# Seven products in place of eight in five more column pairs: query, second gate and output projections of a two-block transformer layer

### What does this kernel compute?

```
u = rmsnorm(h, norm_mix_g)
proj = u @ w_in
qa, ka, va, qb, kb, vb, g_low, ob_gate, gate_a, gate_b = split(proj)
ya = sliding_window_attention(qa, ka, va, sinks, rel_bias) @ w_proj_a
yb = (rmsnorm(gated_linear_attention(qb, kb, vb, log_a)) * silu(ob_gate)) @ w_proj_b
merged = sigmoid(gate_a) * ya + sigmoid(gate_b) * yb
h = h + merged @ w_out
z = rmsnorm(h, norm_ffn_g)
h = h + (silu(z @ w_ffn_gate) * (z @ w_ffn_up)) @ w_ffn_down
```

### What was edited?

Seven products in five more column pairs.

Five pairs of neighbouring column blocks are computed with two groups of seven each: one pair of the input projection's blocks 1 and 2 (`QKV`), two pairs of the second gate (`SIG_B`) and two pairs of `w_out` (`OUT`). The plan strings give the order of tiles in a pair: 0 and 1 are plain tiles of the first and second block, S is a group of seven. The activations' sums for the groups come from a new pair of homes in SBUF (`START`, `EARLY`); for `w_in` and `w_out` they are taken from `xT`. Where the output does not add to `x_sb`, a new step `shared_to` writes the extra banks into the output, and `evac` adds the `acc` banks on DVE (then ACT scales, or applies tanh). The pair of blocks 1 and 2 runs interleaved, with `bias_row` after its second tile. The transposes `ya0`, `ya1` share one slot now, and `yb0`, `yb1` another; the slots of the stretch's second half stand 1.55 tiles apart instead of 2; the transposes `u2`, `u3` move behind the second and third tile of the first gate block.

```diff
+QKV = sevens((2,), ("01S0101S000111",), home=START, ring=((0, 1),), sums="dve", lhs="xT")
+SIG_B = sevens((2,), ("01S0101S000111",), home=EARLY, ring=((0, 1),), sums="dve", lhs="xT")
+OUT = sevens((2, 2), ("0011S0011S0011", "01S01S00001111"), home=EARLY, ring=((0, 1), (0, 1)), sums="dve", lhs="xT")
...
-def block_pair(w, k0, kc, c0, needs, turn, plan, group, between={}):
+def block_pair(w, k0, kc, c0, needs, turn, plan, group, between={}, to=None):
...
-            out.append(("shared", c0, part, group))
-            part += 1
+            out.append(("shared_to", b[0], b[1], group) if to else ("shared", c0, part, group))
+            part += 4 if to else 1
...
-            if n % every == 0 and slots:
+            if n >= every * (given + 1) and slots:
                 out += slots.pop(0)
+                given += 1
...
-    S += weave(first[3:], [[T(3, 0)] + ssq(1, 0), [T(3, 1)] + ssq(1, 1), ssq(1, 2), ssq(1, 3) + roots(1)], 1)
+    g = group_of(QKV, 0, 0, DC)
+    S += weave(first[3:], [[T(3, 0)] + ssq(1, 0), [T(3, 1)] + ssq(1, 1) + [("h_sums", g, 0)], ssq(1, 2), ssq(1, 3) + roots(1),
+                           [("h_split", g)]], 1)
     S += [("half_rms",)]
-    S += weave(w(512, 512, "qkva", 512), [[], [], [("bias_row",)]], 1) + w(1024, 512, "qkva", 1024)
+    S += block_pair("w_in", 0, DC, 512, (), 0, QKV["plans"][0], g, {1: [("bias_row",)]}, ("qkva", 512))[0]
...
-    slots += [both("ya0"), both("ya1"), both("yb0"), both("yb1")]
-    S += weave(dense, slots, 2)
+    slots += [both("ya0") + both("ya1"), both("yb0") + both("yb1")]
+    g = group_of(SIG_B, 0, 0, DC)
+    turns = [i for i, s in enumerate(dense) if s[0] == "tile"]
+    half = turns[7 * 8]
+    woven = weave(dense[:half], slots[:28], 2) + weave(dense[half:], slots[28:] + [[("h_sums", g, 0)]], 1.55)
+    last = [i for i, s in enumerate(woven) if s[0] == "tile"][-1]
+    S += woven[:last] + [("h_split", g)] + woven[last:]
+    for j in range(2):
+        S += block_pair("w_in", 0, DC, IN1_GB + 1024 * j, (), 0, SIG_B["plans"][0], g, {}, ("sigB", 1024 * j))[0]
...
-    blocks = [make_block("w_out", 0, DC, 512 * j, 512, "xT", 0, "add", 512 * j, () if j else merged) for j in range(4)]
-    sums_ = into_norm(2, blocks, {(3, 2): 0, (3, 4): 1, (3, 6): 2})
-    S += sums_[:3] + both("merged3") + sums_[3:]
+    one, rest = block_pair("w_out", 0, DC, 0, merged, 0, OUT["plans"][0], g[0], {0: [("h_split", g[0])], 3: both("merged3")})
+    two, more = block_pair("w_out", 0, DC, 1024, (), 0, OUT["plans"][1], g[1],
+                           {1: rest + pieces_of_norm(2, 0), 3: pieces_of_norm(2, 1), 8: both("u0"), 10: both("u1")})
+    S += one + two + pieces_of_norm(2, 2) + pieces_of_norm(2, 3)
...
+                elif s[0] == "shared_to":
+                    v = lambda b, t: own_view(s[1 + b], t)
+                    p5, p6, p7 = (like(s[1], x) for x in (psO[:].rearrange("p i k -> p (i k)"), bank[0][:], bank[1][:]))
+                    dve.wait_ge(p1_copied, at["group"])
+                    after(dve.tensor_tensor(v(1, 1), v(0, 0), p7, ALU.add))
+                    dve.tensor_tensor(v(0, 1), v(1, 1), p6, ALU.add)
+                    after(dve.tensor_tensor(v(1, 0), v(1, 1), p5, ALU.add))
+                    dve.tensor_tensor(v(1, 1), v(0, 1), p5, ALU.add).then_inc(shared_read, 1)
```

More of the change, by code:

```diff
@@ L244, in make_block @@
 def make_block(w, k0, kc, c0, n, lhs, l0, evac, arg=0, needs=(), turn=0):
-    return dict(w=w, k0=k0, kc=kc, c0=c0, n=n, lhs=lhs, l0=l0, evac=evac, arg=arg, needs=needs, norm=NORM_OF.get(w), ahead=0, turn=turn)
+    return dict(w=w, k0=k0, kc=kc, c0=c0, n=n, lhs=lhs, l0=l0, evac=evac, arg=arg, needs=needs, norm=NORM_OF.get(w), ahead=0, turn=turn,
+                own=False)
 def tiles_in(b):
@@ L338, with group_of, with_sums @@
 U_NEEDS = ("u0", "u1", "u2", "u3")
+def group_of(plan, half, turn, kc):
+    first = (CK + turn) % kc
+    assert first + CK * max(plan["n"]) <= kc
+    return dict(n=plan["n"][half], summed=max(plan["n"]), l0=first, home=plan["home"], ring=plan["ring"][half], sums=plan["sums"],
+                lhs=plan["lhs"], clear=None)
+def with_sums(steps, group, units):
+    first = [i for i, s in enumerate(steps) if s[0] == "summed"][0]
+    i = [n for n, s in enumerate(steps[:first]) if s[0] == "tile"][-1]
+    return [("h_sums", group, units)] + steps[:i] + [("h_split", group)] + steps[i:]
 def schedule():
@@ L406, in schedule @@
     up = lambda j: block_steps("w_ffn_up", 0, DC, 512 * j, 512, "xT", 0, "glu", 0)
-    S += out_of_norm(2, make_block(*gate(0, U_NEEDS)))
+    first = make_block(*gate(0, U_NEEDS))
+    S += after_tiles([("tile", first, k) for k in range(8)], {0: roots(2), 1: both("u2"), 2: both("u3")}) + [("evac", first, (0, 1))]
     S += [("x_sums",)] + weave(up(0), [[], [("angles",)], [], [], [("x_split",)]], 1) + [("swiglu_up", 0, 6)]
@@ L505, in number @@
     out, shapes, wrote, seen, apart, sevenths, held = [], {}, {}, {}, set(), {}, {}
-    c = dict(tile=0, lead=0, block=0, unit=0, split=0, hidden=0, seven=0, places=0, group=0, added=0, kept=0, back=0, after=2, relus=0, silus=0, sums=0, squares=0, root=0, gained=0)
+    c = dict(tile=0, lead=0, block=0, unit=0, split=0, hidden=0, seven=0, places=0, group=0, added=0, kept=0, back=0, after=2, relus=0, silus=0, sums=0, squares=0, root=0, gained=0, owned=0)
     ahead = 0
@@ L569, in number @@
             what = s[1]["evac"]
+            at["group"] = c["group"]
+            c["owned"] += 2 * (what == "qkva" and s[1]["own"])
             at["root"] = wrote.get(("root", 1))
@@ L609, in number @@
                 c["split"] += TRANSPOSES[s[1]][6] in ("split", "gain", "halves")
-            at["shared"] = c["group"] if c["after"] < 2 else None
+            at["shared"] = c["group"] if c["after"] < 2 and c["group"] else None
             c["after"] += 1
@@ L1496, in _ @@
                     ac = acc[b % 2]
-                    if what == "ckv":
+                    if s[1]["own"]:
+                        for t in range(NT):
+                            v = own_view(s[1], t)
+                            if what == "sigB":
+                                block_read(act, at["block"], t)
+                                act.activation(v, v, ACT.Tanh, scale=stat[:, 6 + t:7 + t]).then_inc(sig_b_tanh, 1)
+                            else:
+                                act.wait_ge(own_added, at["owned"] + t + 1)
+                                act.activation(v, v, ACT.Copy, scale=over_rms(s[1]["norm"], t)).then_inc(acc_free[b % 2][t], 1)
+                    elif what == "ckv":
                         acc_ready(act, b, 0, last)
@@ L1801, in _ @@
                     pe.wait_ge(a_lo_split, at["sums"])
[L1802 removed]
+                    seven_products(at["tile"], at["seven"], at["group"], LHS[group["lhs"]], group["l0"] + CK * q, [v[:, :, q] for v in (home["hi"], home["lo"])],
                                    (home["b_hi"], home["b_lo"]), B, ((U + 1) // 2, 0, U % 2), q == 0, q == group["n"] - 1, 0)
```

70 lines of the change are left out of this document (49 added, 21 removed).

### What does the profiler show before the change?

One profiled execution on the slowest core, in us unless ns is written; L12 is line 12 of the kernel. 1 busy time (PEld: TensorE's weight loads), 2 busy tenths in 40 slices (PEclk: granted clock), 3 DMA queues, 4 the chain that ended last, 5 costly groups with the idle time before them and its releaser, 6 DMA issues.

```text
span 2526.1 us, 32950 instructions
## 1 busy us (share of the span) xinstructions
PE 2504.1 (99%) x11871; PEld 2103.8 (83%) x11871; DVE 1874.6 (74%) x2154; ACT 1342.5 (53%) x1801; POOL 394.0 (16%) x295
## 2 busy tenths in 40 slices
PE   9999999999999999999999999999999999999998
PEld 7889888888888888888789988888888888888887
DVE  5556554555799988999966766565669889988985
ACT  5445454444555555555555554455556655665564
POOL 1001100112212300212112301031132101210121
PEclk9999999999999999999999999999999999999999
DMA  7645556575656566565656655465465566556664
GB/s 243 201 145 156 168 168 191 191 238 179 225 192 203 188 207 226 193 201 194 227 182 183 182 148 157 149 217 175 158 220 190 194 209 207 198 199 205 211 213 161
DMA packets 252754, 485.98 MB, mean 192 GB/s; under 512 B 15339, under 2 KB 38844, under 8 KB 251468
## 3 DMA queue, kind: packets, MB, share of 16 engines
q1 hardware_dynamic: 248604, 463.99, 57.5%
q0 software_dynamic: 3696, 20.00, 2.1%
q10 hardware_dynamic: 320, 0.20, 0.0%
HBM read 478.86 MB, written 5.27 MB: 192 GB/s over the span
## 4 chain that ended last, share of the span: by engine, by line
PE 93%; DVE 3%; ACT 1%; issue 1%; DMA 0%; POOL 0%; ACTq 0%; DVEq 0%; POOLq 0%
PE acc L1667 73%; PE acc L1693 6%; PE unit L1693 4%; PE unit L1721 3%; PE psO L1693 2%; PE psS L1693 2%; PE psO L1895 1%; DVE w_lo L2023 1%; PE psS L1787 0%; ACT w_hi L1382 0%; PE psS L1861 0%; PE unit L1787 0%; DVE b_sum_lo L2215 0%; DMA w_raw<-in_w_o_cross 0%; POOL rtmp L1176 0%
## 5 line engine op out<-in xcount | busy, mean ns | idle before, releaser
L2023 DVE TENSOR_TENSOR w_lo<-w_raw,w_hi 128x1024 fp32r<-128x1024 f32 (+6 forms) x570 | 690.6, 1223 | 444.8 <-ACT w_hi L1382 439.6
L1382 ACT ACTIVATE w_hi<-w_raw 128x1024 fp32r<-128x1024 f32 (+6 forms) x570 | 573.3, 1016 | 429.1 <-PE acc L1667 401.2
L1667 PE MATMUL acc<-w_hi,xT_hi 128*128 128x512 f32 (+4 forms) x2020 | 783.1, 388 | 2.3 <-DVE xT_lo L2133 1.8
L1667 PE MATMUL acc<-w_lo,xT_hi 128*128 128x512 f32 (+4 forms) x2020 | 772.0, 382 | 0.0
L1667 PE MATMUL acc<-w_hi,xT_lo 128*128 128x512 f32 (+4 forms) x2020 | 771.4, 382 | 0.0
L1667 PEld LDWEIGHTS acc<-w_hi,xT_hi 128*128 128x128 f32 x2020 | 379.4, 188 | 71.3 <-issue 3.0
L1667 PEld LDWEIGHTS acc<-w_lo,xT_hi 128*128 128x128 f32 x2020 | 379.0, 188 | 70.0
L1667 PEld LDWEIGHTS acc<-w_hi,xT_lo 128*128 128x128 f32 x2020 | 379.6, 188 | 66.1 <-issue 0.5
L2054 DVE TENSOR_TENSOR w_lo<-w_raw,w_hi 128x1024 fp32r<-128x1024 f32 (+1 forms) x204 | 294.7, 1483 | 37.5 <-ACT w_hi L1411 36.3
L1411 ACT ACTIVATE w_hi<-w_raw 128x1024 fp32r<-128x1024 f32 (+1 forms) x204 | 200.1, 1018 | 106.6 <-PE acc L1667 92.4
L1667 PE MATMUL acc<-w_hi,hT_hi 128*128 128x512 f32 x632 | 247.3, 391 | 2.1 <-DVE w_lo L2023 1.4
(11 more groups left out here) (506 smaller groups left out, 3389.0 us busy)
## 6 DMA issues: line engine op xcount, KB each, us to landing
w_raw<-in_w_in SPq DMA_DIRECT2D x168, 512.0 KB, 3.7
w_raw<-in_w_down SPq DMA_DIRECT2D x110, 512.0 KB, 4.3
w_raw<-in_w_up SPq DMA_DIRECT2D x100, 512.0 KB, 4.1
w_raw<-in_w_ffn_down SPq DMA_DIRECT2D x76, 512.0 KB, 4.6
w_raw<-in_w_ffn_gate SPq DMA_DIRECT2D x68, 512.0 KB, 4.4
w_raw<-in_w_ffn_up SPq DMA_DIRECT2D x68, 512.0 KB, 3.8
w_raw<-in_w_out SPq DMA_DIRECT2D x64, 512.0 KB, 4.1
s_raw<-in_w_up SPq DMA_DIRECT2D x28, 512.0 KB, 6.0
```

Of the source, the lines that this page charges most:

```text
L1382: act.activation(w_hi[:, slot, 0:kc, 0:n], w_raw[:, slot, 0:kc, 0:n], ACT.Copy).then_inc(hi_split, 1)
L1667: ins = pe.matmul(ac[t][:, 0:n], a[:, l0 + c, t * P:(t + 1) * P], w[:, slot, c, 0:n], start=start and c == 0 and m == 0, stop=stop and c = ...
L2023: dve.tensor_tensor(w_lo[:, slot, 0:kc, 0:n], w_raw[:, slot, 0:kc, 0:n], w_hi[:, slot, 0:kc, 0:n].bitcast(F32), ALU.subtract).then_inc(lo_ ...
```

### How long did it take before?

| | before |
|---|---|
| runs, us | 2528.5, 2528.8, 2529.35 (median 2528.8) |
| span of the profiled execution, us | 2526.1 |
| PE busy | 2504.1 us, 99% |
| DVE, ACT, POOL busy | 74%, 53%, 16% |
| share of PE in the chain that ended last | 93% |

### What was predicted before the run?

PE, busy for 2504.1 of 2526.1 us, was taken as the bound. The terms -6.8 + 2.9 + 2.6 + 0 + 4.0 gave +2.7 us, from 2528.8 to 2531.5 us, range 2525 to 2536.

### What happened to the run time?

The kernel needs nearly the same time, 0.24% more.

The changed kernel takes 2534.35 us (median of 16 runs, 2532.83 to 2535.69) where the kernel before takes 2528.56 in the runs beside it (16 runs): a ratio of 1.0024, 95% interval 1.0018 to 1.0031. That is 5.8 us slower, just past the 0.2% that was taken as the edge of what can be told from no change. The forecast of 2531.5 had the direction, and the time lies in its range, but about half of the loss is not in the forecast's sum.

A forecast was written before the change was run, and what follows sets the result against it.

The forecast's parts named there:

- 30 matmuls: Ten groups of seven each drop 3 matmuls of 24, at 0.2267 us each: -6.8 us.
- query pair: Input projection's blocks 1 and 2: POOL's sums delay block 0's evac and `brow`, +2.9 us (1.0 to 5.5).
- transposes: `ya0`/`ya1` and `yb0`/`yb1` back to back: third unit waits for its bank, 1.3 us per place, +2.6 (1.8 to 3.2).
- second gate: Its two pairs: DVE has 34.0 of 42.2 us to do, 8 us of cover, so 0 lost.
- output projection: Second `w_out` pair: three POOL gain products of 1.28 us come between DVE's sums, +4.0 us (0.2 to 5.3).
- tile 9: Query pair: PE waits about 1.3 us before its first matmul, released by ACT's evac of block 0.
- `brow`: Query pair's first group: PE waits about 1.6 us before its products in the unit banks, released by `brow`.
- the third transposing unit: At `ya1` and `yb1`: two PE waits of 1 us or more.
- the second `w_out` pair's first group: A wait of about 4 us before it, with DVE's sums stretched to 2 us beside POOL's products.
- POOL's six additions: Query pair's activation sums: 7.56 us as in an earlier place, ending at 39.3.
- C, the slower one: Rival: DVE's splits hold POOL's start chain to 40.5 or more, all four `w_out` products collide; +6.6, 2535.4 us; chance 0.22.
- A and B: Rivals: A, sums early, nothing excludes anything, 2525.0 us, chance 0.13; B, exclusion at the start alone, 2527.7, 0.22.

The follow-up runs named there:

- the run of the three edits: Changed kernel with query pair's groups two tiles later, transposing units in four places, gain products later in POOL's list: 2529.60 us, 1.0003 of the kernel before.
- the five-part kernel: Changed kernel with query pair's and second gate's groups later, transposes apart, gain products later and held by a PE wait: 2524.07 us, 0.9986 of the kernel before.

### Why was the prediction right, and where it was short?

| step of the sum | forecast | measured in the stretches |
|---|---|---|
| 30 matmuls | -6.8 | -1.37 for 6 and -2.72 for 12 once nothing waits: 0.227 to 0.228 each |
| query pair | +2.9 | +3.5 at full clock, +4.0 with a fall |
| transposes | +2.6 | +2.7 |
| second gate | 0 | 0 |
| output projection | +4.0 | +3.7 at full clock, +4.4 to +5.2 with a fall |
| after the first block | 0 | +0.7 to +2.7 in the changed kernel's two executions |

(The losses are the stretch less its value before, plus the matmuls that it saved: A 61.05 - 58.93 + 1.36 = 3.5.) In the first profiled execution the 4.9 us of the span are 3.1 of the steps at full clock, 1.2 of the two falls and 1.1 of D, less 0.5 ahead of A.

**Right.** Every wait came at its place with its releaser: tile 9 behind ACT's evac behind POOL's root behind the sums; `brow` behind the low parts; the third transposing unit; the second `w_out` pair's first group, inside it and not before it, behind sums that POOL's gain products held up. At full clock the steps add up to +3.1 us where +2.7 was forecast, and taking each cause away took its loss away. That they come so close is luck in part: +0.6 in the query pair and -0.3 in the output projection offset each other. And that the time lies in the range is owed to the range's width, since the falls of the clock and stretch D have no term in it.

**Sizes.** POOL's six additions took 8.50 us and not 7.56. The forecast found one stretched addition in the earlier trace rows; there were two, the second on a row between those shown there:

```profile
2436.71 1.61 POOL L1193 TENSOR_TENSOR h_sum_far<-h_sum_far,h_whole_far 128x256 f32<-128x256 f32 x1
```

In the changed kernel three met a split, so the sums were 1.0 late. Tile 9 then waited 2.08 in place of 1.3, and the group for `brow` 0.61 in place of 1.6. In `w_out` three of DVE's instructions lost 1.0 each and not 1.28: both engines gave way in turn, and POOL lost 0.45 on average. Without the products the group still takes 0.5 more than 4.76, where 0.2 to 0.3 was forecast. Of the 3.7 lost there at full clock (the group takes 8.44 us in the run of the three edits) the trace names 2.48, 0.17 and 0.17 as idle; the rest lies beside the waits, where the matmul before one counts for its 0.39 and the one behind it for 0.50, while in a full row they start every 0.2267.

The Trainium skill, "SBUF — State Buffer", section "Who interferes with whom", says that the engine that first gets the shared ports keeps them for the whole instruction, and that a DVE instruction with at most one SBUF input, outside the two-port modes, does not contend with GpSimd. This trace agrees on who meets whom: the evac from PSUM beside the first product kept its length (1.28 for two, as in the earlier trace rows), and with the products away the sums are 0.69. The whole of the recorded lengths is not kept apart here: DVE's stretched instructions start every 1.6 to 1.7 us, less than the 1.97 of 0.69 and 1.28 in a row.

**Short, first: the clock.** The forecast priced a wait at its length. Behind the waits of 2.1 and 2.5 us (and one of 1.4) the granted clock fell to 0.50, 1.2 GHz, for some eight matmuls at 0.43 us. Of the seven executions with a wait before tile 9 three had a fall there, and of the seven with 2.5 us in `w_out` six; none of the executions in which those waits were gone had one, nor had the kernel before. By the stretches a fall added 0.5 us in A (part of it hides `brow`'s 0.6) and 0.7 to 1.5 in C (the expectations had 1.7 for each). What decides whether it comes after a given wait is not settled here: the same 2.5 us went without it in one execution, and two waits of 1.4 to 1.5 us in stretch D (one for `w_lo`, one with no releaser), which all thirteen executions have, went without it in each.

**Short, second: stretch D.** None of its steps is changed, and it took 1900.3 and 1900.6 us before, and 1901.1 to 1903.8 in the eleven executions with the groups. In the squared-relu loops PE waits for `hT_lo` (0.8 to 3.0 us in the list, 0 and 0.9 before). In one such place of the five-part kernel, POOL, then DVE, then PE:

```profile
2168.91 2.42 POOL L1254 TENSOR_TENSOR b_sum<-s_raw 128x1024 f32<-128x1024 f32 x1 [14.65 <-DMA s_raw<-in_w_up]
```

```profile
2169.28 3.13 DVE L2123 TENSOR_TENSOR w_lo<-w_raw,w_hi 128x1024 fp32r<-128x1024 f32 x1
```

```profile
2176.89 1.25 PE L1790 MATMUL unit<-cst,hb 128*128 128x128 f32 x8 [1.45 <-DVE hT_lo L2101]
```

POOL's sum starts when a transfer lands, DVE's split is caught by it (3.13 for 1.22), and PE's transposes are 1.45 late. So a shift in when transfers land against DVE's queue can cost here; that the shorter or longer start shifts them, and always for the worse, was not tried and stays open. The medians point the same way: beyond what A, B and C account for, all ten kernels with the groups lie 0.7 to 2.7 us further above the kernel before. But its own runs spread over some 5 us (2525.1 to 2530.5), far more than its two profiled executions differ, so two executions do not fix its D.

**The rivals.** C, the slower one, came nearest in time (2535.4), and POOL's chain at the start went its way: three splits each held it for 1.0, and the sums ended 8.64 us after the last input where C's 40.5 means 8.85. Its prices did not follow: the query pair lost 3.5 to 4.0 and not 5.5, and three products met the sums, not four, at 3.7 and not 5.3 at full clock. The falls and stretch D made up the difference, so that its nearness in time is luck. A and B needed the gain products to cost nothing. That the clock would fall was not among the rivals; with it, faster and slower would have had other chances.

### What carries over to other kernels?

On an engine that is busy for 100% of a stretch, work taken away is worth its whole time only if what the cheaper form needs is ready: compare, for each new operand, when its maker is done with when its reader comes, and give the reader other work for the difference; here two plain tiles ahead of a group, tiles between the transposes, and a wait that keeps one idle engine out of another's way, turned 5.8 us lost into 3.6 gained. A step placed later in the list of an engine that has nothing else to do starts no later. Price a wait of the matmul engine above its length: the clock may fall behind it.

### What did the runs show of the hardware?

DVE and POOL, both reading two SBUF operands, took turns: three of DVE's 0.69 us instructions took 1.67 to 1.75, and POOL's four products of 1.28 us took 6.91 together. The granted clock fell to half behind waits of 1.4 to 2.5 us in nine of fourteen cases, in otherwise equal executions with and without. And stretches of 58 to 388 us without a fall repeated from one execution to another to 0.06 us, so single profiled executions told apart what medians with an interval of 0.1% could not.
